# A hybrid decoder layer on 8 cores: the first weight slices multiplied high half first, and the position steps moved later

**Profiler page.** One profiled execution on the slowest core, in us unless ns is written; L12 is line 12 of the kernel. 1 busy time (PEld: TensorE's weight loads), 2 busy tenths in 40 slices (PEclk: granted clock), 3 DMA queues, 4 the chain that ended last, 5 costly groups with the idle time before them and its releaser, 6 DMA issues.

```text
span 497.9 us, 8489 instructions; the slowest of 8 cores (495.0 to 497.9 us)
## 1 busy us (share of the span) xinstructions
PE 485.2 (97%) x2680; PEld 410.5 (82%) x2680; DVE 350.4 (70%) x447; ACT 314.1 (63%) x452; POOL 40.8 (8%) x75
## 2 busy tenths in 40 slices
PE   7999999999999999999999999999999989999995
PEld 6788888888888888988999788988888768888883
DVE  2879494765868476664435979986753879998983
ACT  4776434447535444574358898668755599888873
POOL 0203210111010000011122001100002000000001
PEclk9999999999999999999999999999999999999998
DMA  7998997844864667549588999999999999988951
GB/s 204 324 339 255 269 309 270 263 135 159 239 191 160 210 188 215 155 132 283 171 252 243 303 296 296 299 334 312 263 338 329 317 339 313 285 279 252 323 207 42
DMA packets 34874, 125.67 MB, mean 252 GB/s; under 512 B 4176, under 2 KB 4304, under 8 KB 34448
## 3 DMA queue, kind: packets, MB, share of 16 engines
q1 hardware_dynamic: 31632, 114.57, 73.2%
q0 software_dynamic: 2912, 10.23, 7.4%
q10 hardware_dynamic: 288, 0.34, 0.2%
HBM read 124.53 MB, written 0.59 MB: 251 GB/s over the span
## 4 chain that ended last, share of the span: by engine, by line
PE 83%; DMA 8%; ACT 3%; issue 2%; DVE 2%; SPq 2%; ACTq 0%; DVEq 0%
PE bank L490 23%; PE bank L492 23%; PE bank L491 23%; PE bank L531 6%; DMA raw<-in_weights 4%; DMA xs<-in_x 3%; PE bank L559 2%; PE bank L728 1%; ACT wsp L885 1%; PE bank L597 1%; SPq L391 1%; DVE wsp L1161 1%; PE bank L714 1%; PE bank L689 1%; SPq L382 1%
## 5 line engine op out<-in xcount | busy, mean ns | idle before, releaser
L885 ACT ACTIVATE wsp<-raw 128x1024 fp32r<-128x1024 f32 x188 | 196.4, 1059 | 100.7 <-PE bank L492 72.9
L1161 DVE TENSOR_TENSOR wsp<-raw,wsp 128x1024 fp32r<-128x1024 f32 x188 | 221.8, 1226 | 15.9 <-ACT wsp L885 15.2
L490 PE MATMUL bank<-wsp,hT 128*128 128x512 f32 x376 | 149.0, 396 | 3.2 <-DVE wsp L1212 1.6
L492 PE MATMUL bank<-wsp,hT 128*128 128x512 f32 x376 | 146.7, 390 | 0.0
L491 PE MATMUL bank<-wsp,hT 128*128 128x512 f32 x376 | 146.4, 389 | 0.0
L490 PEld LDWEIGHTS bank<-wsp,hT 128*128 128x128 f32 x376 | 70.6, 188 | 19.6 <-issue 5.8
L492 PEld LDWEIGHTS bank<-wsp,hT 128*128 128x128 f32 x376 | 70.6, 188 | 15.0
L491 PEld LDWEIGHTS bank<-wsp,hT 128*128 128x128 f32 x376 | 70.7, 188 | 13.8
L490 PE MATMUL bank<-wsp,actT 128*128 128x512 f32 x132 | 53.4, 404 | 0.0
L492 PE MATMUL bank<-wsp,actT 128*128 128x512 f32 x132 | 51.6, 391 | 0.0
L491 PE MATMUL bank<-wsp,actT 128*128 128x512 f32 x132 | 51.4, 390 | 0.0
(11 more groups left out here) (187 smaller groups left out, 517.4 us busy)
## 6 DMA issues: line engine op xcount, KB each, us to landing
raw<-in_weights SPq DMA_DIRECT2D x204, 512.0 KB, 7.6
begin<-in_weights SPq DMA_DIRECT2D x8, 384.0 KB, 9.8
ahead<-in_weights SPq DMA_DIRECT2D x3, 1024.0 KB, 15.5
rep<-rel_dram POOLq DMA_DIRECT2D x32, 64.0 KB, 5.6
xs<-in_x SPq DMA_DIRECT2D x1, 1024.0 KB, 17.3
begin<-in_mem POOLq DMA_DIRECT2D x1, 1024.0 KB, 12.0
begin<-in_memT POOLq DMA_DIRECT2D x1, 1024.0 KB, 17.9
ahead_bias<-in_weights POOLq DMA_DIRECT2D x1, 1024.0 KB, 12.9
```

The lines of the kernel that those rows point to most:

```text
L490: pe.matmul(o, lhs[0], rhs[0], start=start, stop=False)
L492: return pe.matmul(o, lhs[1], rhs[0], start=False, stop=stop)
L885: e.activation(wsp[:, slot(n), 0, :], come(n), ACT.Copy).then_inc(high_made, 1)
L1161: e.tensor_tensor(wsp[:, slot(n), 1, :], come(n), wsp[:, slot(n), 0, :].bitcast(F32), ALU.subtract).then_inc(low_made, 1)
```

**Starting point.**

| what | value |
|---|---|
| median of 3 runs | 499.74 us (499.34 to 501.34) |
| the profiled execution | 499.76 us |
| its span, slowest of 8 cores | 497.9 us (cores 495.0 to 497.9) |
| PE busy | 485.2 us (97%) |
| DVE busy | 350.4 us (70%) |
| ACT busy | 314.1 us (63%) |
| mean granted TensorE clock | 0.997 to 0.999 of full speed |

**Reference program.**

```
x = x + 0.5 * swiglu_ffn(rms_norm(x, ffn1_norm[l]), ffn1_w_gu[l], ffn1_w_down[l])
h = rms_norm(x, mix_norm[l])
q, k, v, c_pre, b_post, u, g_attn, g_conv = split_cols(h @ w_in[l], IN_WIDTHS)
attn = sliding_window_gqa(q, k, v, positions, rel_bias, sinks[l])
conv = b_post * short_conv(c_pre * u, conv_w[l])
x = x + (sigmoid(g_attn) * attn + sigmoid(g_conv) * conv) @ w_out[l]
x = x + memory_cross_attention(rms_norm(x, xattn_norm[l]), rms_norm(mem, mem_norm[l]), ...)
x = x + 0.5 * swiglu_ffn(rms_norm(x, ffn2_norm[l]), ffn2_w_gu[l], ffn2_w_down[l])
```

**Patch.** In blocks 0 to 4 both tiles are multiplied as soon as the high halves of a weight half and of x are there, then high by the low weights, then the low half of x. ScalarE makes the weight's high half ahead of that of x, and VectorE its low half ahead of that of x; the wait for the constants moves behind the first weight half. Block 4 is fetched and split in two halves. The warm-up goes from 15 to 12 rounds. GpSimd asks for the positions when eight blocks have their high halves (before: two), and VectorE's four steps on them move from ahead of the squares of the halo to behind the activation of chunk 0, with the low halves between them moved accordingly.

```diff
-WARM_UP = 15
+WARM_UP = 12
+HALVED_TOO = 4
...
-                sp.dma_start(raw[:, k % RAW:k % RAW + 1, :], laid(RING[k], 1)).then_inc(raw_in[k % RAW], 16)
+                if RING[k] == HALVED_TOO:
+                    sp.dma_start(raw[:, k:k + 1, hs(0)], laid(RING[k], 1)[:, :, hs(0)]).then_inc(first_half_in, 16)
+                    sp.dma_start(raw[:, k:k + 1, hs(1)], laid(RING[k], 1)[:, :, hs(1)]).then_inc(raw_in[k], 16)
+                else:
+                    sp.dma_start(raw[:, k % RAW:k % RAW + 1, :], laid(RING[k], 1)).then_inc(raw_in[k % RAW], 16)
...
-            pool.wait_ge(high_made, 2)
+            pool.wait_ge(high_made, RAW)
             pool.dma_start(ipos[:, :], places).then_inc(pos_in, 16)
...
+            def halves(n, b, outs, tokens, source):
+                for k in range(2):
+                    kt = 2 * b + k
+                    high, low = parts(n, k * HALF, (k + 1) * HALF)
+                    pe.wait_ge(*((half_high, n + 1), (high_made, n + 1))[k])
+                    if n < HALVED:
+                        pe.wait_ge(h_high, channel(0, kt))
+                    for o, cols in zip(outs, tokens):
+                        pe.matmul(o, source[:, 0, kt, cols], high, start=kt == 0, stop=False)
+                    pe.wait_ge(*((half_low, n + 1), (low_made, n + 1))[k])
+                    for o, cols in zip(outs, tokens):
+                        pe.matmul(o, source[:, 0, kt, cols], low, start=False, stop=False)
+                    if n < HALVED:
+                        pe.wait_ge(h_low, channel(0, kt))
+                    for o, cols in zip(outs, tokens):
+                        ins = pe.matmul(o, source[:, 1, kt, cols], high, start=False, stop=kt == DT - 1)
+                return ins
...
+                    if n <= HALVED_TOO:
+                        ins = halves(n, b, outs, tokens, source)
+                        ins.then_inc(block_done, 1)
+                        continue
...
-            e.wait_ge(const_in, 16)
             for kt in range(2 * HALVED):
                 n, k = divmod(kt, 2)
                 e.wait_ge(first_in[kt], 16)
+                e.activation(wsp[:, n, 0, hs(k)], early_half(n, k), ACT.Copy).then_inc((half_high, high_made)[k], 1)
+                if kt == 0:
+                    e.wait_ge(const_in, 16)
                 high(0, kt, early(kt))
-                e.activation(wsp[:, n, 0, hs(k)], early_half(n, k), ACT.Copy).then_inc((half_high, high_made)[k], 1)
-            emitted = HALVED
+            n = HALVED_TOO
+            for k in range(2):
+                e.wait_ge(*((first_half_in, 16), come_in(n))[k])
+                e.activation(wsp[:, n, 0, hs(k)], come(n)[:, hs(k)], ACT.Copy).then_inc((half_high, high_made)[k], 1)
+            emitted = HALVED_TOO + 1
...
             for kt in range(2 * HALVED):
                 n, k = divmod(kt, 2)
-                low(0, kt, early(kt))
                 e.wait_ge((half_high, high_made)[k], n + 1)
                 e.tensor_tensor(wsp[:, n, 1, hs(k)], early_half(n, k), wsp[:, n, 0, hs(k)].bitcast(F32), ALU.subtract
                                 ).then_inc((half_low, low_made)[k], 1)
-            emitted = HALVED
+                low(0, kt, early(kt))
+            n = HALVED_TOO
+            for k in range(2):
+                e.wait_ge((half_high, high_made)[k], n + 1)
+                e.tensor_tensor(wsp[:, n, 1, hs(k)], come(n)[:, hs(k)], wsp[:, n, 0, hs(k)].bitcast(F32), ALU.subtract
+                                ).then_inc((half_low, low_made)[k], 1)
+            emitted = HALVED_TOO + 1
             keep(SPLIT)
...
             def split_positions():
                 e.wait_ge(pos_in, 16)
                 step(e.tensor_scalar(ihigh[:, :], ipos[:, :], 16, None, ALU.arith_shift_right),
                      e.tensor_scalar(ilow[:, :], ipos[:, :], POS_HIGH - 1, None, ALU.bitwise_and))
-                keep(SPLIT + 1)
+                keep(SPLIT + 4)
                 step(e.tensor_copy(fhigh[:, :], ihigh[:, :]), e.tensor_copy(flow[:, :], ilow[:, :]))
-                keep(SPLIT + 2)
...
             def distances():
...
-                    keep(SPLIT + 4 + n)
+                    keep(SPLIT + 5 + n)
...
-                keep(SPLIT + 6)
+                keep(SPLIT + 7)
...
                     if f == 0 and c == 0:
+                        split_positions()
                         distances()
...
-            split_positions()
+            keep(RAW)
             square_halo()
```

More of the change, by code:

```diff
@@ L221, in build @@
         first_in = [sem(f"first_in{kt}") for kt in range(DT)]
+        first_half_in = sem("first_half_in")
         half_high, half_low = sem("half_high"), sem("half_low")
@@ L503, in rows @@
                     n = block_at(step, b)
-                    if n >= HALVED:
-                        pe.wait_ge(*lows(n))
+                    if n <= HALVED_TOO:
+                        ins = halves(n, b, outs, tokens, source)
+                        ins.then_inc(block_done, 1)
+                        continue
+                    pe.wait_ge(*lows(n))
                     for k in range(2):
                         kt = 2 * b + k
-                        if n < HALVED:
-                            pe.wait_ge(*((half_low, n + 1), lows(n))[k])
                         if norm is not None:
```

**Effect.** Change in run time: +0.49%.

The changed kernel took 502.39 us in the median against 500.24 us for the kernel before on the same chip: ratio 1.0049, 95% interval 1.0033 to 1.0064, about 2.5 us slower (the medians are 2.15 us apart).

What follows compares the result with a forecast made beforehand. TensorE was taken to bound the kernel. VectorE's delays overlap, so the later one sets the time and cancels the early lead: 1.5 to 2 us net slower, 501.5 us predicted, between 499.4 and 503.6 us.

Steps and rivals of the forecast that it cites:

- An earlier opening, 0.5 to 0.8 us, lost at the first transposes: TensorE's opening: high halves first start its stream 0.5 to 0.8 us earlier; 0 to 0.6 us is left at 32.24.
- the 0 to 0.6 that was expected: Landing of x: up to 0.6 us sooner, as the positions no longer go ahead of it.
- The sum on VectorE: Between first activation and distances: position operations 1.5 us, one low half 1.2, late positions up to 1.
- the end of the distances: VectorE's distances, finished at 38.5 us before, were to end about 2 to 3 us later.
- The wait that this would open: TensorE waits for block 12's low half, ready near 43.8, needed near 44.2, coming 0.5 to 2 us later.
- The replicated distances as a second, later wait: VectorE idles 7.20 us until they come at 58.03; later distances delay block 18's low half, ready just as TensorE needs it.
- the emptier queues: DMA queues have drained, so the replicated distances land no later; one condition for a faster kernel.
- The faster time that was tied to this: Replicated distances no later and positions in time: 0.6 us of lead stays, 499.1 us; faster by over 0.5% had chance 0.06.
- The early lead cancelled: Overlapping delays on TensorE are not added; the later sets the time and cancels the opening's lead: 1.5 to 2 us net.
- the two waits that were named: Block 12's low half near 44.2 us, and the replicated distances at 58.03 with block 18's low half behind them.
- The late request: Positions, asked for about 11 us later, may land up to 1 us too late for VectorE.

**Why the prediction was near the time, and which of its steps failed.**

The main cause of the 2.5 us: VectorE's four steps on the positions were put between the activations of chunk 0 and chunk 1, so the activation of chunk 1 comes later, and TensorE, which had not waited there before, now waits for VectorE at the second transposes (which turn that activation, ahead of the first down products): 1.7 to 2.8 us on every core, 2.38 us in the mean. With the position part put back (the early request, the steps ahead of the halo's squares, the low halves in their old order) and the halved blocks kept, the ratio to the kernel before was 0.9991 (0.9977 to 1.0006); with the position part alone in the kernel before it was 1.0065 (1.0042 to 1.0089).

- **An earlier opening, 0.5 to 0.8 us, lost at the first transposes.** This held. TensorE was ready for the first transposes, those of chunk 0, at a mean of 31.05 us, before at 31.89 (start less the wait there); over all profiles it was ready at 30.6 to 31.3 us with the halved blocks and at 31.4 and 31.9 without. But these transposes wait for the activation of chunk 0, which hangs on x. VectorE began that activation 0.27 us earlier and x was first read 0.29 us earlier, inside the 0 to 0.6 that was expected, and the transposes started 0.26 us earlier. The halves alone therefore changed nothing: what they bring is given back at the first transposes as idle time.
- **The sum on VectorE: four steps of 1.5 us, one more low half (the remainder of a weight block) of 1.2, up to 1 us for the late positions.** The terms held. The steps took 1.54 us with their gaps (33.88 to 34.69 and 35.83 to 36.56), the low half 1.2, and the wait for the positions 0 to 1.25 us, 0.65 in the mean. The stretch between the two activations went from 9.96 to 13.38 us, 3.4 us where 2 to 3 had been put down for the end of the distances.
- **The wait that this would open, block 12's low half, 0.5 to 2 us late.** This step failed: the wait was placed wrongly. That low half now stands ahead of the activation of chunk 1 and is ready in time; what comes late is that activation and, behind it, the low half of `actT` (chunk 0's turned activation). The move of the low half costs only what the order adds: with it put back behind the activation, the down product waited 0.50 us for it, and VectorE's way to that product was 0.51 us shorter at equal landing of the positions. The first down product came 2.38 us later (44.10 to 46.48), beyond the range of 0.5 to 2.
- **The replicated distances as a second, later wait.** This step failed too. The distances were finished 3.2 us later (mean 38.4 to 41.5 for the operation that makes `near`), yet VectorE used the replicated ones at 55.58 us, before at 55.49, and TensorE, which needs block 18's low half behind them, waits on no core from 54 to 90 us. The traces show where the lateness went: from GpSimd's write of the distances to its first read of them it is 4.2 us in the mean, before 5.3, and from there to their use 9.0, before 11.0. From 46 to 52 us the DMA moved 158 GB/s for a core in the mean, before 214, which fits the emptier queues that were named as the way to a faster kernel; that these are the reason was not tried. The faster time that was tied to this, 499.1 us, did not follow: it also wanted the positions in time, and even with the positions in time the kernel was 1.1 to 1.5 us slower than before, through the wait that was not foreseen.
- **The early lead cancelled, 1.5 to 2 us net.** The sign and nearly the size came out, in part by luck, as neither of the two waits that were named set the time, and one term was missing, the clock. Behind the new wait TensorE's granted clock fell to 0.50, 1.2 GHz, on some cores. Of two cores of one execution that both waited 2.81 us, the one whose clock fell took 3.14 us from its first down product to its eighth and the other 1.71, and from the transposes to that first product 0.52 against 0.38: about 1.6 us more. In the changed kernel on a second chip, the cores with a mean clock of 0.995 or less took 499.48 us and the others 497.11; some of these 2.4 us is their longer wait, the rest the clock. In all seven counted executions on the first chip the slowest core was one whose clock was 0.993 to 0.995. With products of ones put into the wait, VectorE just as late, no core's clock fell behind it, and the mean span was 497.29 us against 498.29.
- **The late request.** It was counted as up to 1 us of VectorE's time. Asking early again, with the steps left where they were, gave a wait of 1.7 us on every core, no fallen clock, and a mean span 1.5 us over the kernel before, where the position part alone, asked for late, was 2.3 us over it (498.00 against 495.74). The request's lateness lengthens the wait to where the clock falls on some cores.

The Trainium skill, "TensorE: Matmul & The Clock Gate", section "Part 1: The HAM clock gate", says that the array's clock is throttled by default and released by activity, and that an idle array falls back from 2.4 to 1.2 GHz. The fall to 0.50 behind the waits, and the rise from it while TensorE worked without a gap (on the slowest core 0.50 from 48 to 50 us, 0.87 from 50 to 54), agree with the fall and the release; that like waits left other cores at 1.00 is told below.

**What to carry to other kernels.**

Before work is moved out of one gap on a helper engine, look for the next operation on that engine that TensorE waits for, and count everything now ahead of it: here the steps left a place where VectorE's delay was hidden behind the landing of x and entered one with about 1 us of slack (VectorE was 3.42 us later, TensorE waited 2.38). A start gained ahead of a transfer that sets the pace is worth nothing until the transfer itself comes sooner. A new wait of some 2 us on a TensorE that was hardly ever idle may cost more than its length, so the granted clock behind it is to be read core by core, for the slowest core counts.

**What was not expected of the hardware.**

The fall of the clock differed from core to core for like waits. In the two profiles of the changed kernel it fell to 0.50 behind waits at the second transposes of 2.00, 2.33, 2.37, 2.68, 2.77, 2.79 and 2.81 us, and stayed at 1.00 behind others of 2.10, 2.52 and 2.81 us; behind the waits of 1.66 to 1.71 us of the kernel that asks early it did not fall on any core. So one kernel has cores of two kinds, those with a mean clock of 0.995 or less and the others, 2.0 us apart in the mean on the first chip (31 and 29 cores) and 2.4 us on the second (8 and 8), and which core is of which kind changes from one execution to the next.

The mean clock does not say where a fall lay. Core 7 of the first profile of the changed kernel has 0.994, kept 1.00 behind its wait of 2.52 us, and had fallen in the opening instead: 0.61 and 0.53 from 8 to 12 us, behind 2.02 us of idle time after the warm-up. The shorter warm-up is still no rival for the bulk of the falls: with the position part undone and the same 12 rounds, none of 76 counted cores had a mean of 0.995 or less; with the position part alone and the old 15 rounds, 13 of 44 had.
